# Modulation units in groups of four (or two) between the weight units of a phase

### Which function is being tuned?

```python
def trunk_layer(x, cond, p, l, ctx, rows, cols):
    mod = jax.nn.silu(cond) @ p['ada_w'][l] + p['ada_b'][l]
    m = jnp.split(mod[:, None, :], 9, axis=-1)
    h = modulate(x, p['norm_pre'][l, 0], m[0], m[1])
    y = swiglu(h, p['ffn_gate'][l, 0], p['ffn_up'][l, 0], p['ffn_down'][l, 0])
    x = x + 0.5 * m[2] * rmsnorm(y, p['norm_post'][l, 0])
    h = modulate(x, p['norm_pre'][l, 1], m[3], m[4])
    y, new_ctx = token_mixer(h, p, l, ctx, rows, cols)
    x = x + m[5] * rmsnorm(y, p['norm_post'][l, 1])
    h = modulate(x, p['norm_pre'][l, 2], m[6], m[7])
    y = swiglu(h, p['ffn_gate'][l, 1], p['ffn_up'][l, 1], p['ffn_down'][l, 1])
    x = x + 0.5 * m[8] * rmsnorm(y, p['norm_post'][l, 2])
    return x, new_ctx
```

### Which lines change?

Riders in groups.

`between` now places the riders in groups of four at evenly spaced places, and what is left over of a multiple of four at the end. A new function `beside` places all riders of a phase in one group in its middle. In the first layer up0 has 16 riders and down0 8 (four and two groups of four); proj and up1 of the first layer and up0 and proj of the second have two riders each (a pair). The other calls have no riders. Nothing else changes.

```diff
--- before.py
+++ after.py
@@ -300,10 +300,19 @@
 
         def between(units, riders, first=0, rest=0):
 
-            out_, n, r = units[:first], len(units) - first - rest, len(riders)
+            out_, n, r = units[:first], len(units) - first - rest, len(riders) // 4
             for j, u in enumerate(units[first:]):
                 out_.append(u)
-                out_ += riders[j * r // n:(j + 1) * r // n]
+                out_ += riders[j * r // n * 4:(j + 1) * r // n * 4]
+            return out_ + riders[r * 4:]
+
+        def beside(units, riders, first=0, rest=0):
+
+            out_, n = units[:first], len(units) - first - rest
+            for j, u in enumerate(units[first:]):
+                out_.append(u)
+                if j + 1 == n // 2:
+                    out_ += riders
             return out_
 
         def paired(units):
@@ -353,16 +362,16 @@
         PHASES, W = {"first": ada(0, 1, 2) + ada(0, 0, 1)}, []
         for L in range(DEPTH):
             riders = ada(L, 2, 5) if L == 0 else ada(L, 2, 5)[GAP:]
-            PHASES[L, "up0"] = between(paired(up_units(L, 0)), riders[:16], SPLIT)
+            PHASES[L, "up0"] = (between if L == 0 else beside)(paired(up_units(L, 0)), riders[:16], SPLIT)
             PHASES[L, "down0"] = between(down_units(L, 0), riders[16:], 0, 6)
             PHASES[L, "gap0"] = ada(L, 5, 8)[:GAP]
-            PHASES[L, "proj"] = between(paired(proj_units(L)), ada(L, 5, 8)[GAP:], SPLIT, 2)
+            PHASES[L, "proj"] = beside(paired(proj_units(L)), ada(L, 5, 8)[GAP:], SPLIT, 2)
             PHASES[L, "fill"] = fill_units(L)
             PHASES[L, "merge"] = merge_units(L)
             PHASES[L, "out"] = out_units(L)
             riders = ada(L, 8, 9) + (ada(L + 1, 0, 2) if L + 1 < DEPTH else [])
             PHASES[L, "gap1"] = riders[:GAP]
-            PHASES[L, "up1"] = between(paired(up_units(L, 1)), riders[GAP:], SPLIT)
+            PHASES[L, "up1"] = beside(paired(up_units(L, 1)), riders[GAP:], SPLIT)
             PHASES[L, "down1"] = down_units(L, 1)
             if L + 1 < DEPTH:
                 PHASES[L, "gap2"] = ada(L + 1, 2, 5)[:GAP]
```

### What did one profiled run look like?

How to read it: one execution, slowest core, us unless ns; L and a number is a source line. 1 busy time by engine, 2 the same in 40 slices (tenths; PEclk the granted TensorE clock), 3 DMA queues, 4 the chain that set the end, 5 groups by cost and what they waited for, 6 DMA issues and landing times.

```text
span 2228.5 us, 32128 instructions
## 1 busy us (share of the span) xinstructions
PE 2145.9 (96%) x13212; PEld 2022.6 (91%) x13212; DVE 915.8 (41%) x1486; ACT 903.4 (41%) x1269; POOL 1240.8 (56%) x972
## 2 busy tenths in 40 slices
PE   6999999999899999999999999999999899899998
PEld 4999997988898988999979999799888899799997
DVE  5122116446766465121251221534576664622122
ACT  3222323246765534223243232324567546432332
POOL 2666553444478464666646666354435955366663
PEclk8999999999999999999999999999999999899999
DMA  7555674433222384445554446552322235244431
GB/s 282 160 163 172 224 237 162 124 88 95 67 86 86 109 297 117 129 133 171 193 185 124 138 124 234 194 152 87 87 78 76 86 114 176 61 136 128 124 123 67
DMA packets 306921, 311.37 MB, mean 140 GB/s; under 512 B 9923, under 2 KB 285655, under 8 KB 306775
## 3 DMA queue, kind: packets, MB, share of 16 engines
q1 hardware_dynamic: 299671, 303.55, 43.4%
q10 hardware_dynamic: 7104, 5.77, 0.8%
HBM read 305.35 MB, written 3.93 MB: 139 GB/s over the span
## 4 chain that ended last, share of the span: by engine, by line
PE 73%; DVE 12%; ACT 8%; POOL 3%; issue 2%; DMA 1%; SPq 0%; DVEq 0%; ACTq 0%
PE X L588 56%; PE S L588 6%; PE Ab L588 4%; POOL w_lo L525 2%; PE S L705 1%; ACT w_hi L1028 1%; POOL dec L553 1%; POOL dec L552 1%; PE X L766 1%; PE S L795 1%; ACT p L1181 1%; DVE mg_lo L1453 1%; DVE gate_b L1464 1%; PE X L848 1%; DVE root L1560 1%
## 5 line engine op out<-in xcount | busy, mean ns | idle before, releaser
L525 POOL TENSOR_TENSOR w_lo<-raw,w_hi 128x512 fp32r<-128x512 f32 (+1 forms) x872 | 1163.6, 1356 | 947.2 <-ACT w_hi L1028 938.2
L1028 ACT ACTIVATE w_hi<-raw 128x1024 fp32r<-128x1024 f32 (+1 forms) x436 | 453.3, 1041 | 723.6 <-PE X L588 687.7
L588 PE MATMUL X<-h_hi,w_hi 128*128 128x384 f32 x1600 | 539.7, 337 | 12.6 <-DVE h_lo L1518 12.6
L588 PE MATMUL X<-h_lo,w_hi 128*128 128x384 f32 x1600 | 536.8, 335 | 0.0
L588 PE MATMUL X<-h_hi,w_lo 128*128 128x384 f32 x1600 | 536.6, 335 | 0.0
L588 PEld LDWEIGHTS X<-h_hi,w_hi 128*128 128x128 f32 x1600 | 302.0, 189 | 24.5 <-DVE h_lo L1518 15.9
L588 PEld LDWEIGHTS X<-h_lo,w_hi 128*128 128x128 f32 x1600 | 302.0, 189 | 0.0
L588 PEld LDWEIGHTS X<-h_hi,w_lo 128*128 128x128 f32 x1600 | 301.9, 189 | 0.0
L1590 DVE TENSOR_TENSOR prod<-X,silu 128x768 f32<-128x768 f32 x44 | 42.1, 957 | 566.7 <-PE X L588 566.7
L588 PE MATMUL X<-act_hi,w_hi 128*128 128x384 f32 x704 | 236.4, 336 | 0.0
L588 PE MATMUL X<-act_hi,w_lo 128*128 128x384 f32 x704 | 235.3, 334 | 0.0
(11 more groups left out here) (364 smaller groups left out, 3075.3 us busy)
## 6 DMA issues: line engine op xcount, KB each, us to landing
raw<-in_w_in SPq DMA_DIRECT2D x124, 512.0 KB, 3.8
raw<-in_ffn_gate SPq DMA_DIRECT2D x88, 512.0 KB, 3.8
raw<-in_ffn_up SPq DMA_DIRECT2D x88, 512.0 KB, 3.7
raw<-in_ffn_down SPq DMA_DIRECT2D x80, 512.0 KB, 3.5
raw<-in_ada_w SPq DMA_DIRECT2D x48, 512.0 KB, 3.9
hold<-in_ada_w SPq DMA_DIRECT2D x29, 512.0 KB, 5.2
first_w<-in_ada_w SPq DMA_DIRECT2D x16, 512.0 KB, 10.6
hold_a<-in_ada_w SPq DMA_DIRECT2D x16, 512.0 KB, 6.4
```

The source lines that it names most:

```text
L525: ins = nc.gpsimd.tensor_tensor(slot(w_lo, u)[:, part], raw_of(u)[:, part], slot(w_hi, u)[:, part], SUB)
L588: mm = nc.tensor.matmul(dst, w[:, k, m * 128:m * 128 + 128], r_, start=start and k + j == 0, stop=stop and k == u.nk - 1 and j == 2)
L1028: A(slot(w_hi, u), raw_of(u), ACT.Copy).then_inc(hi_ready[u.split], 1)
```

### How fast was the old version?

| | before |
|---|---|
| time, median of 3 runs | 2228.94 us (2228.55 to 2229.42) |
| span of the profiled execution | 2228.5 us |
| TensorE matmul busy | 2145.9 us (96%) |
| VectorE, ScalarE, GpSimd busy | 915.8, 903.4, 1240.8 us |
| share of the chain that ended last: TensorE | 73% |
| TensorE's waits for a rider's load into a raw buffer | 1.2 us in two waits |
| granted clock of TensorE from 1940 to 1945 us | 0.99 |

### Faster or slower?

Change in run time: +2.0%.

| | before | after |
|---|---|---|
| time, median | 2228.89 us (2228.55 to 2229.42) | 2274.76 us (2273.88 to 2275.65) |
| ratio | | 1.0205 (95%: 1.0191 to 1.022) |
| span of the profiled execution | 2228.5 us | 2273.8 us |
| TensorE matmul busy | 2145.9 us | 2152.1 us |
| TensorE's waits for a rider's load into a raw buffer | 1.2 us in 2 | 40.2 us in 13 |

A forecast was written before the change was run, and what follows sets the result against it. TensorE was taken to bound the first layer's first feed-forward. Six groups ending later (about +37 us), pairs saving 1.4 us and part of up to 17 us for the clock gave +47 us: 2276 us, range 2258 to 2290.

The forecast's parts named there:

- TensorE bounds these phases: First layer's first feed-forward: TensorE streams weight units back to back, about 4.15 us each; transfers, ScalarE and GpSimd run ahead.
- The fourth rider's buffer is freed only after the end of the weight unit ahead of the group: Groups of four: buffer waits for the split of the fourth weight unit behind the group; landing 8 to 8.5 us later.
- the output's 0.7 us: ScalarE, groups of four: an output ahead of the rounding adds 0.7 us before the fourth rider's load.
- its other pieces: Chain to the fourth rider's load: 1.1 us on ScalarE, 2.5 us on GpSimd, 3.9 us to landing, plus handovers.
- TensorE idles nearly 7 us a group: Before the fourth rider of each group: TensorE needs it after 1.5 us and idles nearly 7.
- A group ends 5.9 us later: Each group of four, net of the riders' own 3.1 us: 5.9 us later, about +37 us for six.
- in the down phase more: Groups in the down phase: they end later by somewhat more than 5.9 us.
- The granted clock halves behind each wait: TensorE behind each group's wait: granted clock 0.50, costing up to 2.9 us a group, 17 in all.
- a part of 17 us: Clock term for all groups: only part of the 17 us maximum is counted in the +47 us total.
- six busy microseconds at the lower clock: Behind each group's wait: clock at 0.50 for about six busy microseconds, as after an earlier wait of 3.73 us.
- Each switch between weight and modulation units costs 0.34 us: TensorE: each rider of a group but its first saves 0.34 us; 22 switches go, a gain of 7.5 us.
- The strongest way to the other side: Fourth rider's transfer issued before the weight unit ahead ends: only 7.5 us of saved switches remain, 2221 us; faster 0.04.

### Why was the prediction right?

The main cause of the measured 46 us: TensorE waits for the third and fourth rider of each group of four, because the four riders of a group need all four raw buffers and the last of these come free too late. These waits grew from 1.2 to 40.2 us; the halved clock behind them adds about 12 us, and fewer switches between weight and modulation units give some 7 us back. With the riders' loads alone moved two weight units earlier, the grouped kernel took 2220.3 us instead of 2274.8, with no such wait left (the kernel before took 2231.2 us beside the first and 2228.9 us beside the second).

Point by point, the prediction said:

- **TensorE bounds these phases, so what it waits there is lost.** Right. Waits for riders' loads grew from 1.2 to 40.2 us, and the gap behind the two phases started 47.6 us later.
- **The fourth rider's buffer is freed only after the end of the weight unit ahead of the group, and its load lands 8 to 8.5 us behind that.** Right: in the first group that unit ended at 101.8 us and the load was used at 109.9, 8.1 us later, through 0.7 us more of ScalarE's queue for an output, 1.05 us of rounding, 2.49 us of remainder and 3.8 us from there to its use. (The forecast put the output's 0.7 us on top, so its other pieces were that much too long in this group.) Over the six groups it was 7.6 to 9.2 us, 8.4 in the mean. A single rider has the same order of loads but takes the buffer of a unit that was split long before; with groups of two only 1.7 us of waits remain.
- **TensorE idles nearly 7 us a group.** Right in sum, 40.2 / 6 = 6.7 us, but not all before the fourth rider, where it was placed: the third waited 2.2 us in the four groups of the up phase and the fourth 4.2 to 5.1 us, and in the last group of the down phase the second waited as well. The third one's buffer follows the weight unit one earlier, so its load comes late too. This moves idle time within a group and leaves its end where it was.
- **A group ends 5.9 us later, in the down phase more, about +37 us for six.** Right in the main. The waits added 39.0 us, the riders that run in pieces between them 2.4 us, and 6.1 us of switches were saved: +35.3 us, or 5.9 us a group. The down phase was not worse: its two groups waited 6.0 and 6.9 us, those of the up phase 6.5 to 7.3.
- **The granted clock halves behind each wait, for up to 2.9 us a group, and a part of 17 us was counted.** Right: the sum held about 11 us for it, and 12.3 us were counted from the slow steps in the changed kernel's trace. With matmuls put into the waits the clock stayed at 1.00 and the time fell from 2274.8 to 2262.9 us, while the first group's fourth load came no sooner after the unit ahead. But that part was picked between nothing and 17 us without a row that gave it, so its closeness is partly luck. The forecast had six busy microseconds at the lower clock behind each wait, as before in another place; behind the first group it was 4.9 us, and the cost 2.2 us instead of 2.9. The page "TensorE: Matmul & The Clock Gate" of the Trainium skill, section "HAM oscillation — how this bites in real kernels", describes the same pattern, waits for transfers between bursts after which the next matmuls start at the lower clock; the trace agrees, with 0.50 of 2.4 GHz granted from 110 to 113 us behind the first group.
- **Each switch between weight and modulation units costs 0.34 us.** Right: a group of four without waits stretched its step from 0.35 to 2.41 us, so 2.06 us for four riders against 3.1 us for four single ones, 0.34 us for each of the three switches saved. With the riders' loads two weight units earlier the kernel was 0.48% faster than before (0.33 to 0.63%); 22 x 0.34 us of switches and the 1.2 us of old waits, 8.7 us or 0.39%, were to be had. The page "TensorEngine Tiling (Array Packing)" of the Trainium skill, section "Key Properties", says that a change of the tiling mode drains TensorE. The trace agrees that the change costs time, 0.77 us for a rider alone and 0.43 us for one more in a row; that it is the drain, no run here shows.

The two sizes that were off, the wait nearly 2 us too large and the clock about 1 us too small, partly cancel, which is why the total (+47 forecast, +46 measured) is about as close as its terms. That the groups would wait was worked out; that the total came within 1.3 us is partly luck.

The strongest way to the other side was a fourth load issued before the unit ahead of the group ends, at 2221 us. That is the kernel with the loads two weight units earlier: 2220.3 us, beside 2231.2 us for the kernel before. The change was thus a good one in the order of TensorE's work and a bad one in the order of loads that it left as it was.

### What carries over to other kernels?

Before work that shares a ring of buffers is put into groups, follow the last of a group back through the ring: which buffer it takes, what frees it, and whether that waits for the very unit ahead of the group. A group as long as the ring, loaded in an order made for single units, turns a transfer that was hidden into one that is waited for. Where TensorE is busy all through, count for such a wait also the lower clock behind it: here its 12 us added nearly a third to the 39 us of waits.

### What had not been expected of the hardware

A matmul of 128x384 on 32-bit operands that are not rounded took two records and 0.68 us (ten records of five matmuls in 3.49 us), where the rounded operands of the weight units need one record and a step of 0.17 us. This made the first run with matmuls in the waits too long.
